# One decoder layer on one core: value sums taken one by one, branch rows on GpSimd, a row copy moved, and matmuls added in the tail

**Profile.** One profiled execution on the slowest core, in us unless ns is written; L12 is line 12 of the kernel. 1 busy time (PEld: TensorE's weight loads), 2 busy tenths in 40 slices (PEclk: granted clock), 3 DMA queues, 4 the chain that ended last, 5 costly groups with the idle time before them and its releaser, 6 DMA issues.

```text
span 2020.5 us, 20968 instructions
## 1 busy us (share of the span) xinstructions
PE 1597.1 (79%) x7320; PEld 950.4 (47%) x7320; DVE 1171.5 (58%) x3036; ACT 424.9 (21%) x861; POOL 1002.4 (50%) x1067
## 2 busy tenths in 40 slices
PE   9999998899879889998977997564654655676666
PEld 7888887766644455676634551141311111221123
DVE  1110238677667666765676666766777666665422
ACT  2311211224422221421111131121221111211012
POOL 0000004555556546564655666666666666666653
PEclk9999999999977889899987998887877986798888
DMA  7336528899999999999997999999999999999985
GB/s 283 122 138 232 187 82 299 327 411 352 381 373 407 383 376 395 407 411 361 380 379 286 404 382 411 409 343 358 339 356 352 378 353 345 352 335 386 359 309 165
DMA packets 173190, 672.22 MB, mean 333 GB/s; under 512 B 20727, under 2 KB 24439, under 8 KB 159262
## 3 DMA queue, kind: packets, MB, share of 16 engines
q0 software_dynamic: 151520, 546.94, 71.0%
q1 hardware_dynamic: 21494, 123.88, 15.9%
q10 hardware_dynamic: 72, 0.07, 0.0%
HBM read 663.40 MB, written 7.41 MB: 332 GB/s over the span
## 4 chain that ended last, share of the span: by engine, by line
PE 49%; DVE 24%; issue 11%; another core or an unknown queue 6%; DMA 5%; POOL 3%; ACT 1%; SPq 0%; DVEq 0%; PEldq 0%; POOLq 0%
PE PJ L1739 17%; PE PJ L1612 10%; DVE at L1470 10%; PE Y L1787 6%; PE PJ L1596 5%; PE PJ L1623 3%; DMA at<-in_u_tab,idx 2%; DMA at<-in_v_tab,idxV 2%; POOL at L767 2%; POOL at L758 1%; DVE at L1340 1%; PE PJ L1635 1%; PE Y L1825 1%; DVE at L1441 1%
## 5 line engine op out<-in xcount | busy, mean ns | idle before, releaser
L758 POOL DMA_INDIRECT at<-in_u_tab,idx x512 | 488.0, 953 | 619.2 <-DVEq L1358 299.8
L1470 DVE CUSTOM_DVE_ANT_0 at<-at,XD 128x1024 f32<-128x1024 f32 x512 | 610.3, 1215 | 117.8 <-DMA at<-in_u_tab,idx 83.3
L767 POOL DMA_INDIRECT at<-in_v_tab,idxV x512 | 488.4, 954 | 366.4 <-PE Y L1787 147.9
L1787 PE MATMUL Y<-at,at 128*32 128x512 f32 x1920 | 468.8, 676 | 111.8 <-DMA at<-in_v_tab,idxV 75.4
L1739 PE MATMUL PJ<-at,at 128*128 128x264 f32 (+2 forms) x1920 | 418.2, 377 | 14.8 <-issue 8.8
L1739 PEld LDWEIGHTS PJ<-at,at 128*128 128x128 f32 x1920 | 348.3, 194 | 89.7 <-issue 29.0
L1787 PEld LDWEIGHTS Y<-at,at 128*32 128x32 f32 x1920 | 103.2, 118 | 418.6 <-issue 253.9
L1612 PE MATMUL PJ<-at,at 128*128 128x256 f32 (+2 forms) x960 | 231.1, 398 | 18.2 <-issue 13.8
L1612 PEld LDWEIGHTS PJ<-at,at 128*128 128x128 f32 (+2 forms) x960 | 172.4, 183 | 75.3 <-issue 28.8
L1596 PE MATMUL PJ<-at,at 128*128 128x256 f32 (+1 forms) x640 | 146.8, 387 | 5.5 <-issue 5.5
L1596 PEld LDWEIGHTS PJ<-at,at 128*128 128x128 f32 (+1 forms) x640 | 109.3, 173 | 43.9 <-issue 16.8
(11 more groups left out here) (278 smaller groups left out, 1452.8 us busy)
## 6 DMA issues: line engine op xcount, KB each, us to landing
at<-in_w_blk SPq DMA_DIRECT2D x72, 1024.0 KB
at<-in_w_q SPq DMA_DIRECT2D x16, 1024.0 KB, 7.8
at<-in_w_o SPq DMA_DIRECT2D x8, 1024.0 KB, 6.9
at<-in_u_tab,idx POOLq DMA_INDIRECT x512
at<-in_v_tab,idxV POOLq DMA_INDIRECT x512
at<-in_state SPq DMA_DIRECT2D x4, 1024.0 KB
out_st_s<-at SPq DMA_DIRECT2D x4, 1024.0 KB
at<-in_w_pg SPq DMA_DIRECT2D x2, 2048.0 KB
```

Source lines behind the costliest of these rows:

```text
L758: pool.indirect_dma_start(ubuf[slot], None, u_tab, bass.IndirectOffsetOnAxis(rows_of, 0)).then_inc(u_in[slot], 16)
L767: pool.indirect_dma_start(vbuf[slot], None, v_tab, bass.IndirectOffsetOnAxis(rows_of, 0)).then_inc(v_in[slot], 16)
L1470: v.tensor_tensor_reduce(out=t, in0=t, in1=XD[:, :], scale=1.0, scalar=0.0, op0=ALU.mult, op1=ALU.add, accum_out=hraw[:, n % 2, k:k + 1]). ...
L1787: last = mm(Y[32 * c:32 * c + 32, s, :], wpadV[d // PAIR % 2][:, g, :], vbuf[slot][:, 512 * s:512 * s + 512], start=False, stop=final)
```

**Starting point.**

- time, median of 3 runs: 2025.66 us (2019.32 to 2043.39)
- time of the profiled execution: 2022.28 us
- its span: 2020.5 us
- TensorE (PE) matmul busy: 1597.1 us, 79%
- VectorE (DVE) busy: 1171.5 us, 58%
- GpSimd (POOL) busy: 1002.4 us, 50%
- ScalarE (ACT) busy: 424.9 us, 21%
- DMA moved: 672.22 MB, mean 333 GB/s

**Task.**

```python
def block(xb):
    q = (xb @ w_q).reshape(blk, PEER_HEADS, 2, half)
    ...
    sc, ci = lax.top_k(cand, PEER_TOPK)
    ...
    idx = e1 * PEER_NKEYS + e2
    gate = jax.nn.softmax(sc, axis=-1)
    h = jax.nn.gelu(jnp.einsum('thkd,td->thk', u_tab[idx], xb))
    w = gate * h
    return jnp.einsum('thk,thkd->td', w, v_tab[idx])
...
m = sigmoid(g_a) * (y_a @ w_br_a) + sigmoid(g_b) * (y_b @ w_br_b)
x1 = LN(alpha * x + m @ w_o)
x2 = LN(alpha * x1 + peer(x1))
x3 = x2 + (p @ w_pe) * sigmoid(x2 @ w_pg)
```

**Change tried.** The sums of v are planned, waited for and issued one buffer at a time. The sample rows' dots are spread over two steps, one in four gathers, and the four sample sums stand together in pairs; the rest of tile 2 moves by five places. The multiply and add that finish the second tile's branch rows go from VectorE to GpSimd, in between its first gathers. The copy of the first tile's rows, which the dots read, stands right behind the norm that makes them. TensorE runs 3 matmuls ahead of the last part's statistics matmul and 6 behind it, whose results nobody reads.

```diff
-SAMPLE_DOTS_AT, SAMPLE_SUMS_AT = 26, 28
-REST_AT = {0: 18, 1: 20, 2: 27, NT: 30}
+SAMPLE_DOTS_AT, SAMPLE_SUMS_AT, SAMPLE_STEP = 25, 28, 4
+REST_AT = {0: (18, 1), 1: (20, 1), 2: (27, 6), NT: (30, 1)}
...
-    out = mixers(0) + wo[0][:2] + [("first stats",)] + wo[0][2:] + x1[0] + bra1[:1] + turn(0, "t1", 0) + wq[:1]
+    out = mixers(0) + wo[0][:2] + [("first stats",)] + wo[0][2:] + x1[0] + [("row copy", 0)] + bra1[:1] + turn(0, "t1", 0) + wq[:1]
...
-    taken = [[("late rows",)]] + [[("take", e)] for e in wo[1]] + [[e] for e in x1[1]]
-    for k, events in zip((0, 1, 3, 4, 6, 8, 10), taken):
+    taken = [[("take", e)] for e in wo[1]] + [[e] for e in x1[1]]
+    for k, events in zip((1, 3, 4, 6, 8, 10), taken):
...
-            if n == SAMPLE_SUMS_AT and k in (6, 7, 14, 15):
-                out.append(("job", 1, "ssum", k % 2, k // 8))
+            if n == SAMPLE_SUMS_AT and k in (LAG, LAG + 8):
+                out += [("job", 1, "ssum", i, k // 8) for i in range(2)]
...
-            d = FIRST_SUMS.get((n, k), TOPK * (n - 1) + k - 3 - LAG)
-            if d % 4 == 0 and d in range(LAST_PAIR * PAIR) and (d >= TOPK or (n, k) in FIRST_SUMS):
-                out.append(("sums", *divmod(d, TOPK)))
-                if d + 4 == LAST_PAIR * PAIR:
+            if (n, k) in FIRST_SUMS:
+                out += [("sum", 0, FIRST_SUMS[n, k] + i) for i in range(4)]
+            d = TOPK * (n - 1) + k - LAG
+            if d in range(TOPK, LAST_PAIR * PAIR):
+                out.append(("sum", *divmod(d, TOPK)))
+                if d + 1 == LAST_PAIR * PAIR:
                     out += [("base",), ("embed",)]
...
+            def late_rows():
+
+                pool.wait_ge(pj_act, ACT_DONE["job", 0, "bra", 3, 3])
+                pool.wait_ge(pj_dve, DVE_DONE["job", 0, "bra", 3, 1])
+                late_m = gaT[:, :, local(1)]
+                pool.tensor_tensor(late_m, late_m, branch1, ALU.mult).then_inc(pool_chain, 1)
+                pool.wait_ge(pool_chain, 4)
+                pool.tensor_tensor(late_m, late_m, gbT[:, :, local(1)], ALU.add).then_inc(m_ok, KC)
...
+                    if (n, k) == (-1, UB):
+                        late_rows()
...
-                elif what == "late rows":
-                    v.wait_ge(pj_act, ACT_DONE["job", 0, "bra", 3, 3])
-                    late_m = gaT[:, :, local(1)]
-                    link(v.tensor_tensor(late_m, late_m, branch1, ALU.mult))
-                    v.tensor_tensor(late_m, late_m, gbT[:, :, local(1)], ALU.add).then_inc(m_ok, KC)
+                elif what == "row copy":
+                    row_copy(*args)
...
-                for i in range(4):
-                    slot, before, _ = V_PLACE[v_number(n, k) + i]
-                    pe.wait_ge(v_in[slot], 16 * (before + 1))
-                    g = tokens_of(d // PAIR, (d + i) % PAIR)
-                    c = g // 8
-                    for s in range(2):
-                        last = mm(Y[32 * c:32 * c + 32, s, :], wpadV[d // PAIR % 2][:, g, :],
-                                  vbuf[slot][:, 512 * s:512 * s + 512], start=False, stop=final)
-                    last.then_inc(v_used, 1)
+                slot, before, _ = V_PLACE[m]
+                pe.wait_ge(v_in[slot], 16 * (before + 1))
+                g = tokens_of(d // PAIR, d % PAIR)
+                c = g // 8
+                for s in range(2):
+                    last = mm(Y[32 * c:32 * c + 32, s, :], wpadV[d // PAIR % 2][:, g, :],
+                              vbuf[slot][:, 512 * s:512 * s + 512], start=False, stop=left <= 4)
+                last.then_inc(v_used, 1)
...
+            def keep_busy(n):
+
+                pe.wait_ge(px2_ok, PARTS - 1)
+                for _ in range(n):
+                    mm(Z[PARTS - 2], ident[:, :], y_base[:, piece(0)], start=True, stop=True)
...
+                    if args[0] == PARTS - 1:
+                        keep_busy(3)
                     pe.wait_ge(pst_ok, args[0] + 1)
                     mm(R[:, 0:6 * PARTS], same_row, part_stats, start=True, stop=True).then_inc(mixed, 1)
-                elif what == "sums":
-                    sums(*args)
+                    if args[0] == PARTS - 1:
+                        keep_busy(6)
+                elif what == "sum":
+                    value_sum(*args)
```

More of the change, by code:

```diff
@@ L49, with sample_at @@
 SAMPLE_ROUTES_AT = 19
-SAMPLE_DOTS_AT, SAMPLE_SUMS_AT = 26, 28
-REST_AT = {0: 18, 1: 20, 2: 27, NT: 30}
+SAMPLE_DOTS_AT, SAMPLE_SUMS_AT, SAMPLE_STEP = 25, 28, 4
+REST_AT = {0: (18, 1), 1: (20, 1), 2: (27, 6), NT: (30, 1)}
+def sample_at(n, k):
+    b, odd = divmod(TOPK * (n - SAMPLE_DOTS_AT) + k, SAMPLE_STEP)
+    return b if odd == 0 and b in range(S) else None
 def group(j):
@@ L274, in plan @@
     for j, at in REST_AT.items():
-        behind.setdefault((at, 1), []).append(("order", j))
+        behind.setdefault(at, []).append(("order", j))
         for k, e in enumerate(rest(j)):
-            behind.setdefault((at, k + 2), []).append(e)
+            behind.setdefault(divmod(TOPK * at[0] + at[1] + 1 + k, TOPK), []).append(e)
             if e[2] == "pe":
-                behind.setdefault((at, k + 4), []).append(("take", e))
-    taken = [[("late rows",)]] + [[("take", e)] for e in wo[1]] + [[e] for e in x1[1]]
-    for k, events in zip((0, 1, 3, 4, 6, 8, 10), taken):
+                behind.setdefault(divmod(TOPK * at[0] + at[1] + 3 + k, TOPK), []).append(("take", e))
+    taken = [[("take", e)] for e in wo[1]] + [[e] for e in x1[1]]
+    for k, events in zip((1, 3, 4, 6, 8, 10), taken):
         behind[-1, k] = events + behind.get((-1, k), [])
@@ L285, in plan @@
         for k in range(TOPK if n <= ITERS else LAG):
-            if n == SAMPLE_DOTS_AT and k % 2 == 0:
-                out.append(("sample dot", k // 2))
+            if sample_at(n, k) is not None:
+                out.append(("sample dot", sample_at(n, k)))
             if n == SAMPLE_SUMS_AT and k == 0:
                 out.append(("sample weights",))
-            if n == SAMPLE_SUMS_AT and k in (6, 7, 14, 15):
-                out.append(("job", 1, "ssum", k % 2, k // 8))
+            if n == SAMPLE_SUMS_AT and k in (LAG, LAG + 8):
+                out += [("job", 1, "ssum", i, k // 8) for i in range(2)]
             if n == SAMPLE_SUMS_AT + 1 and k in (5, 7):
@@ L307, in plan @@
                     out.append(("spread", n // 2))
-            d = FIRST_SUMS.get((n, k), TOPK * (n - 1) + k - 3 - LAG)
-            if d % 4 == 0 and d in range(LAST_PAIR * PAIR) and (d >= TOPK or (n, k) in FIRST_SUMS):
-                out.append(("sums", *divmod(d, TOPK)))
-                if d + 4 == LAST_PAIR * PAIR:
+            if (n, k) in FIRST_SUMS:
[4 more added lines that the diff above has]
+                if d + 1 == LAST_PAIR * PAIR:
                     out += [("base",), ("embed",)]
+            d = TOPK * (n - 1) + k - 3 - LAG
             if d % 4 == 0 and d in range(LAST_PAIR * PAIR, ITERS * TOPK):
@@ L316, in plan @@
                 out += [("masks",), ("compact",)]
-            b = (TOPK * (n - SAMPLE_DOTS_AT) + k + 1) // 2
-            if k % 2 and b in range(S):
-                out += [("job", 1, "row", b, s) for s in range(2)]
+            if sample_at(n, k + 1) is not None:
+                out += [("job", 1, "row", sample_at(n, k + 1), s) for s in range(2)]
             out += choices.get((n, k), [])
@@ L376, in u_number @@
 def u_number(n, k):
-    before = k // 2 + 1 if n == SAMPLE_DOTS_AT + 1 else S if n > SAMPLE_DOTS_AT else 0
-    return n * TOPK + k + before
+    behind = (n - SAMPLE_DOTS_AT - 1) * TOPK + k
+    return n * TOPK + k + (min(behind // SAMPLE_STEP + 1, S) if behind >= 0 else 0)
 def u_sample(b):
-    return U_SAMPLE + 3 * b
+    return U_SAMPLE + (SAMPLE_STEP + 1) * b
 def v_number(n, k):
@@ L784, in _ @@
                         pool.wait_ge(first_ok, k // (TOPK // 2) + 1)
-                    if n == SAMPLE_DOTS_AT and k % 2 == 0:
-                        gather_u(u_sample(k // 2), idxT[:, FIRST + k // 2:FIRST + k // 2 + 1])
+                    b = sample_at(n, k)
+                    if b is not None:
+                        gather_u(u_sample(b), idxT[:, FIRST + b:FIRST + b + 1])
+                    if (n, k) == (-1, UB):
+                        late_rows()
                     if n + 1 < ITERS:
@@ L1459, in route, with row_copy @@
                             idxv_ok, 1)
+            def row_copy(j):
+                v.wait_ge(x1_ok, 2 * (j + 1))
+                link(v.tensor_copy(XD[:, :], x1[:, j, :]))
             def dot(n, k):
                 m = u_number(n, k)
-                if n % PH == 0 and k == 0:
-                    v.wait_ge(x1_ok, 2 * (n // PH + 1))
-                    link(v.tensor_copy(XD[:, :], x1[:, n // PH, :]))
+                if n and n % PH == 0 and k == 0:
+                    row_copy(n // PH)
                 slot, before, _ = U_PLACE[m]
@@ L1767, in make_scores, with value_sum @@
                 last.then_inc(s_done, 1)
```

(23 more changed lines are left out.)

**Estimate beforehand.** The prediction took row-gather transfers as the limit from about 400 us to the tail, with some slack later. Credits of 14 + 3 + 1 = 18 us off 2025.7 gave about 2008 us, range 1975 to 2034 us.

**Outcome.** New time over old: 1.0444, so slower.

The changed kernel takes 2123.57 us (median of 10 runs, 2113.27 to 2130.97) against 2035.42 us for the kernel before in the same comparison: a ratio of 1.0444, 95% interval 1.0408 to 1.0481. It is slower by about 88 us. (The forecast was reckoned from the first three runs of the kernel before, 2025.66 us.) The profiled execution took 2125.2 us, its span is 2123.5 us.

A forecast was written before the change was run, and what follows sets the result against it.

The forecast's parts named there:

- sum of credits: Whole kernel: 14 us from 1300 to 1700 us, 3 us at the start, 1 us in the tail, 18 us in all.
- the transfers as the limit: From 600 to 900 us: transfer engines busy 1.00 of the stretch at 395 GB/s, so row gathers set the pace.
- The credit of 14 us for a higher transfer rate: From 1300 to 1700 us: 354 to 395 GB/s would save 41 us; a third credited, as VectorE holds much back.
- GpSimd's waits for the sums: Between 400 and 1300 us: 118.5 us in 33 pieces should mostly shrink; nothing credited, transfers being already nearly full.
- The way to the other side: 33 stalls move onto TensorE, 1 us each; projections end 33 us later, about 2058 us; slower by over 2% given 0.07.
- The credit of 4 us for the start and the tail: Start: 3 us with the row copy moved up, GpSimd's branch rows about even; tail: 1 us net from added matmuls.

**Why the prediction was wrong.**

**The main cause.** Forecast was 2008 us, 18 us faster; the kernel became 88 us slower. One value sum uses a quarter of TensorE's columns (32 of 128), and the order before put four sums for four different quarters next to each other, so that all four took 1.94 us. The change put them one by one, some two by two, between the projections, where one alone takes 1.90 us and two together 1.92. TensorE was busy with the sums for 697.3 us in place of 468.8. Putting the sums back in fours, with all the rest of the change kept, brought 2026.26 us, 0.9954 of the kernel before; the one-by-one order alone, put into the kernel before, took 1.0406 times as long; and four sums kept together but sent to one and the same quarter took 7.05 us a group and made the kernel 1.0791 times as long.

**Where it shows in the time.** From 400 us to the end of the query projections TensorE had little slack. The rows are those of all instructions, then those of the sums alone, for the kernel before:

```profile
400.00:1203.00 803.00, 712.39 (x3311) 446.37 (x3310) 535.67 (x1373) 199.17 (x400) 450.36 (x472) 0.91 0.97 381
...
400.00:1203.00 803.00, 155.04 (x928) 37.53 (x928) 0.91 0.97 381
```

and for the changed kernel, up to the same point of the work:

```profile
400.00:1277.00 877.00, 826.70 (x3311) 448.20 (x3310) 537.94 (x1387) 201.07 (x400) 450.09 (x473) 0.96 0.93 351
...
400.00:1277.00 877.00, 327.75 (x940) 65.30 (x940) 0.96 0.93 351
```

The first number behind the length is TensorE's busy time. The sums were busy for 328 us in place of 155, 173 more. TensorE as a whole was busy for 827 us in place of 712, only 114 more. Of the 58 us between the two, 41 are overlap: a record begins about 0.07 us before its neighbour ends, there are more joins between sums and other matmuls, and the time that both cover rose from 12 to 53 us. The other matmuls' own time fell by 18 us, from 570 to 552, while the mean granted clock went from 0.91 to 0.96. TensorE's idle time paid 40 us (803 - 712 = 91 us before, 877 - 827 = 50 after), and the stretch became 74 us longer. On the chain that ended last, the sums' share of the stretch went from 10.2% to 28.3%, some 82 and 248 us. These are two single executions, 103 us apart in span; the other 29 us lie behind the projections.

**The step that failed.** The prediction took TensorE's work on the sums as given and moved only waits. Its sum of credits has no term for them, and they became 228.5 us longer (468.8 to 697.3). It read "the change frees a value buffer after each row sum instead of after every group of four" as the change. But the kernel before already freed each buffer by its own sum and waited for each gather by itself; what changed was which matmuls stand next to each other, and the prediction did not ask what a sum costs when it stands alone. It also took the transfers as the limit from 600 to 900 us, where TensorE was busy for 274 of 300 us; with TensorE at 291 us the rate of the transfers fell from 395 to 373 GB/s. It had the means: the profile before shows sixteen records in 1.94 us, and its page the shape 128*32 beside a store to one of four 32-row parts.

**The credit of 14 us for a higher transfer rate** between 1300 and 1700 us did not come: the rate fell from 354 to 346 GB/s. GpSimd's waits for the sums between 400 and 1300 us did halve, 118.5 to 56.5 us, as forecast; with the sums back in fours they were 121.6 us, so the earlier places of the sums did this. But its waits for the dots grew from 94.7 to 229.7 us. The trace shows the link: up to the end of the projections, TensorE ended 159 us of VectorE's idle time and 46 us before, so VectorE came later to the dots that free the buffers of u.

**The way to the other side** was named as in-order waits of 1 us at 33 places, which gave 2058 us. The direction was that of later projections, but mechanism and size were wrong: up to the end of the projections most sums pay, and not by a wait but by their own running time. TensorE waited there less than before, 50 us in place of 91.

**The credit of 4 us for the start and the tail** was about right in size, 3 us by the earlier copy and 1 us in the tail, but not for the reason given. GpSimd takes 2.35 us for each of the two branch-row operations and VectorE 1.22, as estimated twice as long, yet the output projection starts 3.4 us earlier (317.32 us in place of 320.76), since GpSimd starts 5.7 us earlier than VectorE did. The moved row copy is not on this path, and the first dot starts at 317.2 us, 317.0 before. In the tail the last gate product fell from 5.38 to 3.69 us, but the stretch from the last sum to its start grew from 4.0 to 5.4 us, since the added matmuls stand in the queue ahead of work that is ready; together 0.3 us. It took 3.69 us in all five kernels with these matmuls and 4.75 to 6.27 us in the three without, so the gain of one execution is between nothing and some 1.4 us. All parts of the change but the order of the sums were worth about 9 us together.

**What stays open.** With the sums one by one only in the later steps the kernel took 1.0094 times as long as the kernel before, against 0.9954 with all sums in fours, some 28 us more. The later steps had less to lose: behind the projections 75 sums of the kernel before ran alone too, 1.90 us each (TensorE waited there for gathers of v, 65 us in 60 places), so its sums were busy there for 313 us, and the changed kernel's for 370. How much of the 28 us is their running time and how much is TensorE standing at more places for gathers is not settled. The profile of the kernel with each group in one quarter needed 833 us from the last projection to the end (2190.4 - 1357.0), less than the changed kernel's 846 (2123.5 - 1277.3), though its sums run longer; that speaks for a part of waits, but single profiles scatter by about as much.

The Trainium skill says in "TensorE: Matmul & The Clock Gate", Part 3 (Packing small matmuls), that matmuls whose outputs lie in different 32-partition strips run concurrently in the array, and that matmuls start and end strictly in program order. This case's traces agree with the first: 1.94 us for four sums together in four strips, 1.90 us for one, and 7.05 us for four in one strip. They fit the second: neighbours among the sums that have a projection between them gain nothing, 1.90 us each.

**What to carry to other kernels.**

Before a group of small matmuls is pulled apart, read from the timeline what the group takes and what one member takes alone; when both take the same time, the group shares the array, and its order is part of its cost. Release per member what the group holds, as the kernel before did, but keep the issue together. And where an engine is near full in a stretch, ask of every reordering what it does to that engine's busy time before any wait is credited.

**What was not expected of the hardware.**

Two sums to two quarters took 1.92 us, hardly more than one at 1.90; but in twos the kernel was only 0.8% over fours (1.0034 against 0.9954), although the sums were busy for 574.5 us in place of 478.8. Four sums to the same quarter took 7.05 us, which is less than four times 1.90 (7.60): neighbours in one quarter save about 0.18 us each.

The mean granted clock of the whole execution rose from 0.890 to 0.919 where TensorE's busy share rose from 79% to 83%. Up to the end of the projections it rose from 0.91 to 0.96, and the matmuls other than the sums took 18 us less there (570 to 552 us); that the clock alone gave these 18 us back is not shown.

A group planned as four does not always run as four. Up to the end of the projections most groups did (50 rows of four, median 1.94 us); behind them, where TensorE waits for gathers, 75 sums of the kernel before ran alone at 1.90 us.
